# A value unit of the gated recurrence placed behind the fourteenth projection tile instead of the tenth

## The edit

On TensorE the slot's first value unit is issued behind tile `t == 13` and not behind tile `t == 9`. On VectorE its cast is issued behind the second group of states and not ahead of the second mask. The other units stay where they are.

```diff
@@ pe_heads
                     if t in M_AT:
                         m = 2 * M_AT.index(t)
                         pe_M(e, ha, m)
                         pe_M(e, ha, m + 1)
-                    if t == 9:
+                    if t == 13:
                         pe_vu(e, s, vu, 0)
                     if t == 14:
                         pe_vu(e, s, vu, 1)
@@ dve_heads
                     for g in (0, 2, 1, 3):
                         dve_scan(e, hp, 0, g)
                     dve_ends(e, hp, 0)
-                dve_vu(e, vu, 0)
                 dve_mask(e, ha, 1)
                 if hp < NH:
                     dve_qk_product(e, hp, 0)
                 dve_states(e, ha, range(2, 4))
+                dve_vu(e, vu, 0)
                 dve_mask(e, ha, 2)
                 if hp < NH:
                     dve_qk_inverse(e, hp, 0)
```

## What the kernel has to compute

```python
q, v, zf, zb, g = jnp.split(hh @ w_in, 5, axis=-1)   # per head: 128 columns each
q = silu(q)
f = lb + (1.0 - lb) * sigmoid(z)                     # zf and zb; logf = log(f), k = 1 - f
# for each direction, chunks of 64 tokens:
b = cumsum(logf)
scores = einsum('bhtk,bhsk,bhtsk->bhts', q, k, exp(b_t - b_s), lower triangle)
o = scores @ v + (q * exp(b)) @ S
S = exp(b_last) * S + (k * exp(b_last - b)).T @ v
...
y = (rms(o_forward + o_backward) * silu(g)) @ w_out
```

## Where the time went without the edit

| What | Value |
| --- | --- |
| median of the timed runs | 1887.73 us |
| lowest of them | 1885.24 us |
| the profiled execution, its own time | 1890.09 us |
| its span on the slowest core | 1888.5 us |
| TensorE matmuls (PE) busy | 1595.7 us, 84% |
| VectorE (DVE) busy | 1518.9 us, 80% |
| ScalarE (ACT) busy | 1276.6 us, 68% |
| GpSimd (POOL) busy | 534.8 us, 28% |
| projection tiles (L793) on TensorE | 534.5 us busy, 2560 matmuls |
| value units (L816) on TensorE | 136.5 us busy, 1152 matmuls |

### Its profile

One profiled execution on the slowest core, in us unless ns is written; L12 is line 12 of the kernel. 1 busy time (PEld: TensorE's weight loads), 2 busy tenths in 40 slices (PEclk: granted clock), 3 DMA queues, 4 the chain that ended last, 5 costly groups with the idle time before them and its releaser, 6 DMA issues.

```text
span 1888.5 us, 35341 instructions; the slowest of 8 cores (1876.6 to 1888.5 us)
## 1 busy us (share of the span) xinstructions
PE 1595.7 (84%) x10464; PEld 853.9 (45%) x10464; DVE 1518.9 (80%) x1956; ACT 1276.6 (68%) x1795; POOL 534.8 (28%) x744
## 2 busy tenths in 40 slices
PE   1799999999999999999986998878778778776987
PEld 0366555565556665566654444323223223222333
DVE  1686787887878878888876676499999999997986
ACT  1755667766667666677765233598898998898522
POOL 1134333344334344333342000022242242232000
PEclk9699999999999999999996999989889889898989
DMA  9523144431445324443227554224334334327246
GB/s 201 125 28 47 31 76 64 72 50 30 65 64 82 43 41 58 59 64 53 35 98 179 156 201 143 28 40 66 46 48 69 47 47 70 47 41 206 64 133 208
DMA packets 161778, 152.15 MB, mean 81 GB/s; under 512 B 100772, under 2 KB 133668, under 8 KB 159798
## 3 DMA queue, kind: packets, MB, share of 16 engines
q0 software_dynamic: 77216, 62.79, 24.6%
q1 hardware_dynamic: 81304, 78.69, 14.8%
q10 hardware_dynamic: 3072, 8.39, 1.5%
HBM read 164.20 MB, written 40.30 MB: 108 GB/s over the span
## 4 chain that ended last, share of the span: by engine, by line
PE 41%; issue 19%; ACT 18%; DVE 16%; POOLq 2%; POOL 1%; DMA 1%; DVEq 1%; ACTq 0%; SPq 0%
PE ps L793 13%; PE ps L674 6%; PE ps L716 5%; PE ps L1004 4%; PE ps L1040 3%; ACT arena L1361 3%; ACT arena L1245 2%; DVE arena L1831 2%; DVE arena L1616 2%; DVE arena L1574 2%; PE ps L1062 2%; POOLq L467 2%; PE ps L816 2%; ACT arena L1399 2%; DVE arena L1609 1%
## 5 line engine op out<-in xcount | busy, mean ns | idle before, releaser
L793 PE MATMUL ps<-arena 128*128 128x512 bf16 (+1 forms) x2560 | 534.5, 360 | 23.5 <-ACT arena L1217 20.4
L793 PEld LDWEIGHTS ps<-arena 128*128 128x128 bf16 x2560 | 240.7, 98 | 257.5 <-issue 39.9
L500 POOL TENSOR_SCALAR arena<-arena,small 128x512 f32<-128x512 f32 (+1 forms) x160 | 175.4, 1098 | 355.7 <-ACT arena L1217 354.7
L1004 PE MATMUL ps<-arena 128*128 128x512 bf16 (+1 forms) x640 | 157.4, 414 | 72.4 <-DVE arena L1758 69.4
L1062 PE MATMUL ps<-arena 128*128 128x512 bf16 (+1 forms) x640 | 170.7, 381 | 54.9 <-ACT arena L1361 49.7
L1574 DVE SCALAR_TENSOR_TENSOR arena<-arena,small,ps 128x128 f32<-128x128 f32 x512 | 148.2, 342 | 45.1 <-PE ps L848 23.9
L1361 ACT ACTIVATE arena<-ps,rgvh 128x512 f32<-128x512 f32 (+1 forms) x320 | 178.6, 655 | 8.3 <-PE ps L1062 4.0
L1217 ACT ACTIVATE arena<-ps 128x512 f32<-128x512 f32 (+1 forms) x160 | 85.6, 554 | 124.1 <-PE ps L793 123.9
L575 POOL TENSOR_TENSOR arena<-arena 128x2048 f32<-128x2048 f32 x14 | 65.9, 4709 | 339.8 <-DVE arena L1807 339.8
L520 POOL TENSOR_SCALAR arena<-arena,small 128x128 bf16<-128x128 f32 x352 | 125.6, 371 | 111.8 <-DVE arena L1574 64.2
L816 PE MATMUL ps<-arena 128*128 128x256 bf16 x1152 | 136.5, 272 | 7.2 <-DVE arena L1582 6.9
(11 more groups left out here) (175 smaller groups left out, 3244.9 us busy)
## 6 DMA issues: line engine op xcount, KB each, us to landing
arena<-hgw POOLq DMA_DIRECT2D x32, 512.0 KB, 9.7
arena<-adaw POOLq DMA_DIRECT2D x12, 1024.0 KB, 10.4
arena<-x SPq DMA_DIRECT2D x4, 2048.0 KB, 33.3
arena<-rgw POOLq DMA_DIRECT2D x32, 256.0 KB, 9.8
arena<-x SPq DMA_DIRECT2D x16, 512.0 KB, 5.3
x<-arena SPq DMA_DIRECT2D x16, 512.0 KB, 3.0
arena<-x SPq DMA_DIRECT2D x64, 128.0 KB, 3.7
out<-arena ACTq DMA_DIRECT2D x64, 128.0 KB, 2.6
```

What stands on the lines that cost most here:

```text
L500: e.tensor_scalar(out=sv, in0=sv, scalar1=c1v[:, h:h + 1], scalar2=c0v[:, h:h + 1], op0=ALU.mult, op1=ALU.add).then_inc(g_FR, 1)
L793: mm = e.matmul(pj_bank(h, t)[:, 0:sz], lhsT=wq[:, kc, i * 128:(i + 1) * 128], rhs=hT0[:, kc, s0:s0 + sz], start=(kc == 0), stop=(kc == 7))
L1004: mm = e.matmul(XL[:, s0:s0 + sz], lhsT=wx[c % 2][:, kc, :], rhs=hT1[:, kc, s0:s0 + sz], start=(kc == 0), stop=(kc == 7))
```

## Measured

The kernel now needs 1.1% less time.

The changed kernel takes 1866.26 us (median), the kernel before, timed beside it, 1888.18 us. The ratio is 0.9886 with a 95% interval of 0.9867 to 0.9905, which is 17.9 to 25.1 us less, with 21.5 us in the middle. Executions in which the cores of one die showed a lower granted clock are left out of every ratio here, while the times given as measured are medians of all executions.

What follows compares the result with a forecast made beforehand. The prediction took TensorE to bound the slot up to its fifteenth projection tile, followed by a wait for ScalarE. 14 slots at about 1.1 us gave 15 us less, so 1873 us, range 1868 to 1883 us.

Steps and rivals of the forecast that it cites:

- The wait for ScalarE is what the change removes: TensorE, before each slot's sixteenth projection tile: its 1.22 us idle goes, as the fourteenth tile's eviction comes near 747.6.
- The cast moves into idle time and adds nothing: VectorE: the first value unit's cast shifts into idle time ahead of the third mask and adds nothing.
- VectorE follows and doesn't become the bound: VectorE, states' matmuls behind the sixteenth tile: its 1.39 us wait a slot just exceeds the 1.24 us TensorE gives back.
- 14 slots at about 1.1 us, 15 us together: Sum over the slots with value units: about 1.1 us saved in each of 14, 15 us, so 1873 us.
- the wait's row: TensorE's wait before the sixteenth tile, over the stretch read: 13 times, 16.1 us in total.
- By the waits alone: Alternative sum from TensorE's waits before the sixteenth tile: 16.1 us saved, 1871.6 us.
- this overlap: TensorE, neighbouring matmul groups: tiles eleven to fourteen start about 1.75 us earlier, 1.91 less the overlap.
- The two units in one bank as the way to slower: Value units share one bank: late states delay the moved cast, the second unit waits about 1 us a slot, 1902 us.

## Afterwards

### Why the prediction was right about the cause and wrong in the size

The prediction was 1873 us with a range of 1868 to 1883 us. The kernel takes 1866.26 us, which is below the range. The direction and the mechanism held; one term of the sum, the gain of a slot, was too small.

The main cause of the gain is TensorE's wait for ScalarE ahead of the sixteenth projection tile of each slot. ScalarE evicts the thirteenth tile, loads a table, runs Ln and two Exp, loads the table back and only then evicts the fourteenth, which the sixteenth tile needs. The moved value unit fills this wait. The distance between the starts of the matmuls on either side was 1.49 us (once 1.77) and is 0.11 us now. The periods of the 14 slots with value units, each from VectorE's first copy of the states in one slot to that in the next, fell from 799.2 to 779.6 us together, 19.6 us of the 21.5 us measured.

- *The wait for ScalarE is what the change removes*: right. With the unit one tile further up than in the change, still behind the thirteenth, the kernel took 1867.98 us (ratio to the kernel before 0.9870, 0.9818 to 0.9921); one tile further up again, ahead of the thirteenth, 1889.27 us (0.9985, 0.9961 to 1.0009), as before. With eight matmuls more in the second unit of the kernel before, it took 1889.51 us (0.9987, 0.9951 to 1.0024) and the slots didn't grow: the wait swallowed them.
- *The cast moves into idle time and adds nothing*: right. With the cast moved alone the kernel took 1888.95 us, a ratio of 0.9998 (0.9968 to 1.0028). The move is still needed, as VectorE works in a fixed order: with the unit moved and the cast left in place the kernel took 1929.36 us, 2.0% more than before.
- *VectorE follows and doesn't become the bound*: right, by a narrow margin. It used to wait 1.43 us for the matmuls of the states behind the sixteenth tile; now those end, in the slot read, at 734.26 us (733.65 + 0.61) and VectorE comes to them at 734.64, 0.38 us late. This costs nothing yet, because some steps later VectorE still waits 0.96 us for ScalarE's states (L1255), as before (1.04 us).
- *14 slots at about 1.1 us, 15 us together*: this step failed. The slots gave back 1.40 us each, 19.6 us together. The prediction had the wait's row, 16.1 us over 13 times, or 1.24 us each, and wrote 1.1 without a reason from any row. By the waits alone it named 16.1 us, but the stretch read holds only 13 of the 14 waits. And the row itself is short: an idle time in brackets counts from the end of the matmul before, and such ends overlap the next start, 1.91 us of duration against 1.75 us between the starts of neighbouring groups. The prediction used this overlap for the tiles that move up, and left it out of the wait, where 0.16 us a slot must be added: 1.22 + 0.16 = 1.38 us. One slot waits longer (1.77 where the others have 1.49), which makes 13 x 1.38 + 1.66 = 19.6 us. Sixteen matmuls more, 1.75 us of work, lengthened the slots of the kernel before by 0.39 us, which agrees with 1.38 (0.37 expected) better than with 1.22 (0.53). With 19.6 us the sum is 1887.73 - 19.6 = 1868.1 us, just inside the range; that the kernel came out below it lies in the 2 us outside these slots, which stay open (below).
- *The two units in one bank as the way to slower* (the second unit waits for a late cast of the moved one, 1902 us): it didn't come. In the slot read the moved unit's cast starts at 727.53 us and ends at 728.22; the second unit starts at 730.17.

The Trainium skill, "TensorE: Matmul & The Clock Gate", section "Step-by-step: what each phase is for", says that the drain of one matmul overlaps the fill of the next, so that a stream is faster than its latencies added up. The trace agrees: a value unit lasts 1.91 us, and the next group starts 1.75 us after its start.

The 2 us between the 19.6 us of the slots and the 21.5 us of the timed runs are not settled. The time outside the 14 periods (span less periods on each core, median of the cores) was 1082.7 us before and 1079.1 us after. But it was also 1080.4 us with the unit behind the twelfth tile and 1082.9 us with sixteen matmuls more, two kernels that change nothing outside the slots and are no faster; so one execution of each kernel doesn't tell such a difference from the spread. And the interval of the timed difference, 17.9 to 25.1 us, holds 19.6.

### What to carry to other kernels

When an engine waits at a fixed place for a long piece of another engine's work, find the instruction that starts this piece, and move independent work from ahead of that instruction to behind it. Here a place two tiles later but still ahead of it saved nothing, and both places tried behind it saved the same. Move what consumes it on an in-order engine as well, or that engine waits in its place. To price a wait of TensorE, take the distance between the starts on either side and subtract the normal distance, as the idle time in a row is short by the overlap of matmuls (here 1.22 us in the row, 1.38 us by the starts). Extra work put into the wait measures it directly.

### What the runs showed of the hardware that was not expected

The earlier inverse brings GpSimd's work on the forget gates (L500) beside VectorE's inverse products (L1656, L1660), and some of each slow down. GpSimd and VectorE before, from their timelines:

```profile
749.49 1.76 POOL L500 TENSOR_SCALAR arena<-arena,small 128x512 f32<-128x512 f32 x2 [4.76 <-ACT arena L1217]
```

```profile
748.57 1.29 DVE L1660 SCALAR_TENSOR_TENSOR arena<-arena 128x512 bf16<-128x512 f32 x2
```

and after:

```profile
731.60 3.16 POOL L500 TENSOR_SCALAR arena<-arena,small 128x512 f32<-128x512 f32 x2 [3.62 <-ACT arena L1217]
```

```profile
731.22 1.28 DVE L1656 SCALAR_TENSOR_TENSOR arena<-arena 128x512 bf16<-128x512 f32 x2
732.42 1.70 DVE L1660 SCALAR_TENSOR_TENSOR arena<-arena 128x512 bf16<-128x512 f32 x2
```

Two instructions on GpSimd take 3.16 us in place of 1.76 us, and the two of L1660 on VectorE 1.70 us in place of 1.29 us. The two of L1656 keep their 1.28 us, though GpSimd's work has begun beside the second. Over the kernel GpSimd's busy time rises from 534.8 to 563.3 us, nearly all of it in L500 (175.4 to 203.6 us). It stays off the path that sets the slot, since the periods with the unit behind the thirteenth tile and those of the change gave back the wait in full. The Trainium skill, "SBUF — State Buffer", section "Who interferes with whom", says that a VectorE instruction with two inputs in SBUF contends with a GpSimd instruction that reads SBUF. The trace agrees in part: both lines have two inputs in SBUF and meet L500, but of their four instructions only the last gets longer (from 0.69 to 1.10 us). That the contention is the cause is not shown, as no run here parts the two.

ScalarE's table loads take 1.28 us each, and the Ln starts at 725.50, 1.29 us after the load's start at 724.21. The Trainium skill, "ScalarE: Activation LUTs", section "What ACT_TABLE_LOAD costs", states 1283 ns for the load, which agrees, and a drain that makes it 2.66 us for the whole switch, which does not. The load here started 0.02 us after the eviction ahead of it had ended (723.59 + 0.60), so that the measured 1.3 us is what a switch costs in this kernel.
